# Hybrid attention and mixture-of-experts layer on one core: order of tables, low halves, norm rows, first weight loads, b2 and turns changed

## Chip, cores and metric

One core of one Trainium2 chip. The metric is device microseconds of one execution, the median of three runs. Engines: PE is TensorE, ACT is ScalarE, DVE is VectorE, POOL is GpSimd, SP is the engine that issues most DMAs.

## What is computed

512 tokens of width 1024, all in float32. First half: RMS norm, one projection to 2304 columns (q, k, v of two head groups), norm of q and k per head, windowed attention with sinks (group A) and dilated attention (group B), an output projection and the residual. Second half: RMS norm, a router, the four best of 32 experts per token.

```python
proj = rms_norm(x, attn_norm_g) @ w_in
x = x + concat([windowed_sink_gqa(..), dilated_attention(..)]) @ w_out
hf = rms_norm(x, ffn_norm_g)
top_v, top_i = lax.top_k(hf @ w_router + b_router, 4); gates = softmax(top_v)
# per expert e, for the tokens that chose it:
a = xg @ w1[e] + b1[e]; glu, lin = split(a)
act = min(glu, 7) * sigmoid(1.702 * glu) * (clip(lin, -7, 7) + 1)
y = act @ w2[e] + b2[e]          # times gate, added to x
```

## The kernel before

Every large product is made of three passes of fp32r matmuls: a high half of each operand is a rounded copy (made by ACT), the low half is the rest (made by DVE as a difference), and high x high, high x low and low x high are added up in PSUM.

**Projection.** `BLOCKS` are five ranges of columns, each in two halves over the depth: ten weight halves m = 0 to 9. `win_high(m)` (ACT) and `win_low(m)` (DVE) make the halves; the high ones lie in two pairs of buffers, `win_hi_first` for m < 4 and `win_hi` after. PE runs half m for four token tiles, and after each tile of the second half it turns a piece of the block before (`turn_piece`), whose scaled copy is made by ACT for even pieces and by DVE for odd ones (`copy_piece`). Two PSUM banks serve the pieces, so piece n waits for the copy of n - 2. DVE also reduces the squares of q and k, and ahead of the block loop it makes distance tables, three branch masks and the log table (L842 to L862), with `win_low(2)` between them, then `wr` and `tg`.

**Attention.** 64 units of scores, softmax, turning and values. Each set of 8 units of group A has a small exponential of the sinks (`sink_exp`).

**Output projection, norm, router.** Per token tile t: PE makes x1 in two halves, DVE adds the residual, ACT squares, DVE makes the variance, POOL the power -1/2, DVE `scale_hf(t)`, ACT issues the store of hf rows. PE turns x1 and makes the logits; DVE `choose(t)` takes the four best. Then slots of tokens per expert are counted, indices are cast (L1252), and POOL gathers the rows of expert 0 (`gather`, with a small `tick` instruction ahead of each indirect DMA). SP meanwhile issues b2 and weight loads as soon as the output projection is done.

**Experts.** An item is one expert with up to 96 tokens. Its first product has 8 chunks of w1 (1 MB, 12 matmuls each), its second 4 chunks of w2. The ring has 12 places in SBUF; SP reloads a place when PE has used it (`chunk_used`). ACT makes a chunk's high half 4 chunks ahead, DVE the low half 3 ahead, in its place. The order on PE per item i: bias rows (`add_bias`), chunks 0 to 7 of w1 of item i with `turn_act(i-1)` after chunk 0, slots of item i+2 after chunk 4, `turn_x(i+1)` after chunk 6, then the second product of item i-1. On DVE, with c the chunk: `lo_part`, then at c = 1 `act_low`, c = 7 `clamp_lin`, c = 8 `activate`, c = 9 `x_low` after `lo_part`. Item 0 has only a first product. In item 1, `spread_b2(t)` follows each of the chunks 0 to 3 (gates times b2, banks 4 and 5), DVE adds it to `acc` (L1231), clears `act_hi` and `act_lo`, and SP stores `acc` to the output, to which later items scatter. After the last item: `turn_act`, `act_high`, a fourth `lo_part`, `act_low`, the last second product in banks 4 and 5, scaling and scatter.

Here all 2048 choices fit 32 items.

## Time and profile before

| | |
|---|---|
| median of three runs | 1514.66 us (1514.60 to 1514.92) |
| profiled execution | 1529.6 us, span 1527.8 us |
| mean granted clock of PE | 0.970 |
| busy share: PE, DVE, ACT, POOL | 96%, 81%, 65%, 23% |
| longest groups | w_lo by DVE 860.6 us (384 of 2279 ns), w_hi by ACT 714.2 us (384 of 1909 ns) |
| chain of waits that ended last | PE 75%, DVE 2%, issue 1%, DMA, ACT and POOL under 1% |
| HBM read, written | 433.09 MB, 16.78 MB |

The profile's slices of the granted clock are at 9 of ten over the experts and fall to 6 in two places, around 153 to 191 us (attention) and 306 to 344 us (before the first expert). A granted clock of 0.50 is 1.2 GHz and 1.00 is 2.4 GHz. "Idle before" in brackets is the time an engine stood before an instruction, with what ended it.

### The profile page before, as it was taken

Reading aid. Unit: us, or ns where it says so; the run is one execution under the profiler, and the core shown is the slowest. Engines: PE = TensorE matmul, PEld = TensorE weight load, DVE = VectorE, ACT = ScalarE, POOL = GpSimd, SP = SyncE. Lnnn points to the kernel's source line nnn. Section 1 sums busy time; section 2 is a strip of 40 time slices with the busy share of each in tenths; the row PEclk is TensorE's granted clock in tenths of the full one; section 3 lists DMA queues with packets and bytes.
Section 4 is the critical chain, followed back from the end, with each engine's and each line's share of the span. In section 5 each row is a group of like instructions: output and inputs, shape, how many; then the busy total and the mean of one; then the engine's idle time right before and its main releaser. Section 6 shows DMA issues by size and latency. Waiting matters only on the chain.

```text
span 1527.8 us, 21171 instructions
## 1 busy us (share of the span) xinstructions
PE 1469.0 (96%) x7248; PEld 1188.2 (78%) x7248; DVE 1232.8 (81%) x1228; ACT 999.4 (65%) x848; POOL 355.0 (23%) x219
## 2 busy tenths in 40 slices
PE   6999999957999999999999999999999999999996
PEld 5887678845688888888888888888888888888885
DVE  6545455357799999999999899999999999999884
ACT  4444464144477777777777777777777777777773
POOL 1127272021022222222222222222222222222221
PEclk8999699968999999999999999999999999999998
DMA  7102003265799999999999999999999999999981
GB/s 266 56 1 111 1 1 118 104 252 187 284 390 382 369 371 372 370 359 377 375 377 377 369 378 364 377 372 375 375 369 374 364 374 364 377 371 381 374 310 22
DMA packets 89039, 450.31 MB, mean 295 GB/s; under 512 B 9024, under 2 KB 10064, under 8 KB 56240
## 3 DMA queue, kind: packets, MB, share of 16 engines
q1 hardware_dynamic: 81008, 421.84, 71.7%
q0 software_dynamic: 7392, 25.96, 7.3%
q10 hardware_dynamic: 608, 2.11, 0.3%
q8 instruction: 19, 0.31, 0.1%
q14 instruction: 12, 0.10, 0.0%
HBM read 433.09 MB, written 16.78 MB: 294 GB/s over the span
## 4 chain that ended last, share of the span: by engine, by line
PE 75%; DVE 2%; issue 1%; DMA 0%; ACT 0%; POOL 0%; DVEq 0%; POOLq 0%; ACTq 0%
PE ps L1513 69%; PE ps L1495 2%; PE ps L1525 1%; PE ps L1501 1%; PE ps L1477 1%; DVE w_lo L1176 1%; PE ps L1553 1%; DMA x_tok<-hf_rows,g_idx 0%; DVE lin L1196 0%; DVE x_lo L1181 0%; DVE act_lo L1186 0%; POOL out L524 0%; DVE act_tok L1201 0%; DVE acc L1231 0%; ACT sig L735 0%
## 5 line engine op out<-in xcount | busy, mean ns | idle before, releaser
L1176 DVE TENSOR_TENSOR w_lo<-w,w_hi 128x2048 fp32r<-128x2048 f32 x384 | 860.6, 2279 | 0.0
L715 ACT ACTIVATE w_hi<-w 128x2048 fp32r<-128x2048 f32 x384 | 714.2, 1909 | 103.4 <-PE ps L1513 97.2
L1513 PE MATMUL ps<-w_hi,x_hi 128*128 128x512 f32 x1024 | 290.1, 405 | 1.9 <-DVE x_lo L1181 1.9
L1513 PE MATMUL ps<-w_lo,x_hi 128*128 128x512 f32 x1024 | 276.9, 392 | 0.0
L1513 PE MATMUL ps<-w_hi,x_lo 128*128 128x512 f32 x1024 | 276.6, 392 | 0.0
L523 POOL TENSOR_TENSOR tick<-half_pow 128x1 f32<-128x1 f32 x32 | 160.6, 5018 | 446.6 <-ACT y_tok L751 446.6
L1513 PEld LDWEIGHTS ps<-w_lo,x_hi 128*128 128x128 f32 x1024 | 193.6, 189 | 42.1
L1513 PEld LDWEIGHTS ps<-w_hi,x_lo 128*128 128x128 f32 x1024 | 193.7, 189 | 41.9
L1513 PEld LDWEIGHTS ps<-w_hi,x_hi 128*128 128x128 f32 x1024 | 183.3, 190 | 47.7 <-issue 13.9
L1513 PE MATMUL ps<-w_hi,act_hi 128*128 128x512 f32 x512 | 160.9, 395 | 4.5 <-DVE act_lo L1186 4.5
L1513 PE MATMUL ps<-w_hi,act_lo 128*128 128x512 f32 x512 | 160.3, 394 | 0.0
L1513 PE MATMUL ps<-w_lo,act_hi 128*128 128x512 f32 x512 | 160.0, 394 | 0.0
L513 POOL TENSOR_TENSOR tick<-half_pow 128x1 f32<-128x1 f32 x34 | 13.4, 395 | 498.8 <-PE ps L1495 414.5
L730 ACT ACTIVATE arg<-ps,limit 96x1024 f32<-96x1024 f32 x32 | 35.6, 1113 | 141.3 <-PE ps L1513 141.3
L1191 DVE TENSOR_SCALAR lin<-ps 96x1024 f32<-96x1024 f32 x32 | 39.1, 1221 | 97.1 <-PE ps L1513 97.1
L1513 PEld LDWEIGHTS ps<-w_hi,act_hi 128*128 128x128 f32 x512 | 96.9, 189 | 26.3 <-issue 4.7
L1513 PEld LDWEIGHTS ps<-w_lo,act_hi 128*128 128x128 f32 x512 | 96.8, 189 | 22.3
L1513 PEld LDWEIGHTS ps<-w_hi,act_lo 128*128 128x128 f32 x512 | 96.8, 189 | 21.7
L1378 PEld LDWEIGHTS ps<-qkv,probs_t 128*128 128x128 f32 x416 | 54.1, 209 | 20.9 <-ACT probs_t L640 12.2
L633 ACT ACTIVATE probs<-probs,neg_max 128x512 f32<-128x512 f32 (+2 forms) x64 | 40.6, 635 | 42.7 <-DVE neg_max L922 23.6
L751 ACT ACTIVATE y_tok<-ps,s_gate 96x1024 f32<-96x1024 f32 x32 | 35.6, 1113 | 46.4 <-PE ps L1513 46.4
L1322 PE MATMUL ps<-w_lo,xt_hi 128*128 128x512 f32 (+1 forms) x160 | 60.7, 380 | 0.0
(243 smaller groups left out, 1540.3 us busy)
## 6 DMA issues: line engine op xcount, KB each, us to landing
w<-in_w SPq DMA_DIRECT2D x384, 1024.0 KB, 7.5
raw<-in_w_in SPq DMA_DIRECT2D x8, 1024.0 KB, 8.6
raw<-in_w_out SPq DMA_DIRECT2D x1, 4096.0 KB, 12.6
acc<-in_x SPq DMA_DIRECT2D x4, 512.0 KB, 5.4
hf_rows<-hf ACTq DMA_DIRECT2D x4, 512.0 KB, 4.5
out<-acc SPq DMA_DIRECT2D x4, 512.0 KB, 2.6
raw<-in_w_in SPq DMA_DIRECT2D x2, 512.0 KB, 8.5
x_tok<-hf_rows,g_idx POOLq DMA_INDIRECT x34, 8.1
```

The source lines that it names most:

```text
L523: pool.tensor_tensor(tick[:, 1:2], half_pow[:, 0:1], half_pow[:, 1:2], ALU.add).then_inc(scatter_open, 1)
L633: act.activation(probs[:, u % 4, 0:w], probs[:, u % 4, 0:w], ACT.Exp, scale=-1.0, bias=neg_max[:, u:u + 1], accum_out=den[:, u:u + 1]).the ...
L715: act.activation(w_hi[slot(i, c) % HR][:, :], ring[slot(i, c)][:, :], ACT.Copy).then_inc(hi_done, 1)
L730: act.activation(arg[:, :], bank(0, 2)[0:CAP, :], ACT.Relu, scale=-1.0, bias=limit[0:CAP, 0:1]).then_inc(arg_ready, 1)
L751: act.activation(y_tok[:, :], bank(4, 2)[0:CAP, :], ACT.Copy, scale=s_gate[:, 0:1]).then_inc(y_ready, 1)
L1176: dve.tensor_tensor(w_lo_at[slot(i, c)][:, :], at_c[:, :], w_hi[slot(i, c) % HR][:, :].bitcast(F32), ALU.subtract).then_inc(lo_done, 1)
L1191: dve.tensor_scalar(lin[:, :], bank(2, 2)[0:CAP, :], -LIMIT, 1.0, ALU.max, ALU.add).then_inc(lin_ready, 1)
L1322: last = pe.matmul(bank(g % 6)[:, 0:hi - lo], lhs[:, 4 * h + k, tokens_t], rhs[:, k, :], start=(h == 0 and k == 0 and n == 0), stop=(h == ...
L1378: last = pe.matmul(bank(6 + s)[:, (u % UN) * HD:(u % UN + 1) * HD], probs_t[:, u % 4, (k - k0) * P:(k - k0 + 1) * P], v, start=(k == k0), ...
L1477: last = pe.matmul(list_at(j), sel[:, t, :], tg[:, t, :], start=(t == 0), stop=(t == NT - 1))
L1495: last = pe.transpose(bank(6 + k // 4)[:, (k % 4) * CAP:(k % 4 + 1) * CAP], x_tok[:, k * P:(k + 1) * P], ident[0:CAP, 0:CAP])
L1513: last = pe.matmul(bank(b), lhs[:, k, :], rhs[:, cols], start=(begin and j == 0 and m == 0), stop=(end and j == len(pieces) - 1 and m == 2))
```

## The change

- Projection: `win_high(2)` on ACT and `win_low(2)` on DVE come directly after half 1; `win_hi_first` now serves m = 2 and 3 only. The tables of DVE go into the block loop: distances and two branches in block 1, the third branch and the log table in block 2, the small tables in block 3, each after `win_low(2b+2)`.
- `sink_exp` stands three units earlier.
- Norm of the last token tile: DVE multiplies x1 by the gain in two halves (`weigh_hf`), ACT scales by the norm and stores. The copy of x1 for the router comes after the variance and the second weighing.
- SP waits for the first gather before it issues b2 and the loads behind it.
- A one-column sigmoid on ACT after the exponential of the gates.
- Item 0: `x_high(1)` and `x_low(1)` come before the sigmoid and the clamp. `spread_b2` 0 and 1 follow item 0's first product, in banks 4 and 6; 2 and 3 follow chunks 0 and 1 of item 1. Only the padding columns of `act_hi` and `act_lo` are cleared.
- Every item from 1 on: `turn_act(i)` after the third chunk of the second product, with waits for `x_lo_done` and `act_ready`; `x_low(i+1)` before `lo_part` at c = 9.
- Tail: no turn, `act_high` and `act_low` write to `x_hi` and `x_lo`, `act_low` before the fourth `lo_part`; the last product uses banks 0 and 1.

```diff
@@ SP @@
             sp.wait_ge(out_done, 2 * NT)
+            sp.wait_ge(gathered, 16)
             sp.dma_start(b2_rows[:, :], b2[0]).then_inc(b2_in, 16)
@@ ACT @@
-                if m in (2, 3) or m >= 6:
+                if m >= 6:
                     wait_half_used(act, m - 2)
+                elif m >= 4:
+                    wait_half_used(act, m - 4)
...
             square_x(3)
+            win_high(2)
             act.wait_ge(rstd_x, NT)
...
-                if kind == "a" and u == 8:
-                    sink_exp(it, 0)
-                if it in (1, 2) and u == 0:
-                    sink_exp(it - 1, 1)
+                if kind == "a" and u % UN == 5:
+                    sink_exp(it, u // UN)
...
+            act.wait_ge(hf_weighed, 2)
+            act.wait_ge(rstd_1, NT)
+            act.activation(hf[:, NT - 1, :], hf[:, NT - 1, :], ACT.Copy, scale=stat[:, 7 + NT:8 + NT]).then_inc(hf_ready, 1)
+            store_hf(NT - 1)
...
-            store_hf(NT - 1)
             act.wait_ge(gap_ready, 1)
             act.activation(top_w[:, :, :], top_w[:, :, :], ACT.Exp).then_inc(gap_exp, 1)
+            act.activation(sig[:, 0:1], half_pow[0:CAP, 0:1], ACT.Sigmoid)
...
-                    if c == 7:
+                    if c == 7 and first:
+                        x_high(i + 1)
+                        sigmoid(i)
+                    elif c == 7:
                         sigmoid(i)
                         x_high(i + 1)
...
+            act_high(n_items - 1, x_hi)
             y_scale(n_items - 2, used(n_items - 1, CH - 1))
-            act_high(n_items - 1)
-            y_scale(n_items - 1, used(n_items, CH - W1C - 1))
+            y_scale(n_items - 1, used(n_items, CH - W1C - 1), 0)
@@ DVE @@
+            win_low(2)
+            head_gains()
...
                         win_low(2 * b + 2)
+                    if b == 1:
+                        distances()
+                        for window, dil in BRANCHES[:2]:
+                            branch(window, dil)
+                    elif b == 2:
+                        branch(*BRANCHES[2])
+                        log_table()
+                    elif b == 3:
+                        small_tables()
...
+            def weigh_hf(t, h):
+
+                cols = slice(h * 512, (h + 1) * 512)
+                dve.wait_ge(x1_done, 2 * t + h + 1)
+                dve.tensor_tensor(hf[:, t, cols], acc[:, t, cols], gain_b[:, cols], ALU.mult).then_inc(hf_weighed, 1)
...
+                if t == NT - 1:
+                    weigh_hf(t, 0)
                 residual(t, 1)
-                copy_x1(t)
-                variance(t)
-                if t < NT - 1:
+                if t == NT - 1:
+                    variance(t)
+                    weigh_hf(t, 1)
+                    copy_x1(t)
+                else:
+                    copy_x1(t)
+                    variance(t)
                     scale_hf(t)
             choose(NT - 1)
-            scale_hf(NT - 1)
...
+            def add_b2(t):
+                dve.wait_ge(b2_spread, t + 1)
+                dve.tensor_tensor(acc[:, t, :], bank(b2_bank(t), 2), acc[:, t, :], ALU.add).then_inc(b2_added, 1)
...
+                    if c == 9:
+                        x_low(i + 1)
+                    if second and c == 4:
+                        act_low(i - 1)
                     lo_part(i, c + LO_LEAD)
...
-                    if second and c < NT:
-                        dve.wait_ge(b2_spread, c + 1)
-                        dve.tensor_tensor(acc[:, c, :], bank(4, 2), acc[:, c, :], ALU.add).then_inc(b2_added, 1)
-                        if c == NT - 1:
-                            for tile in (act_hi, act_lo):
-                                dve.memset(tile[:, :, :].bitcast(F32), 0.0).then_inc(act_zeroed, 1)
-                    if c == (1 if not second else 4) and not first:
+                    if second and c < 2:
+                        add_b2(2 + c)
+                    if second and c == 1:
+                        for tile in (act_hi, act_lo):
+                            dve.memset(tile[:, :, CAP:].bitcast(F32), 0.0).then_inc(act_zeroed, 1)
+                    if c == 1 and not first and not second:
                         act_low(i - 1)
...
                     if c == 7:
+                        if first:
+                            x_low(i + 1)
                         clamp_lin(i)
                     if c == (7 if first else 8):
                         activate(i)
-                    if c == (7 if first else 9):
-                        x_low(i + 1)
+                    if first and c == 7:
+                        add_b2(0)
+                        add_b2(1)
...
+            act_low(n_items - 1, x_lo, x_hi)
             lo_part(n_items, LO_LEAD)
-            act_low(n_items - 1)
@@ PE @@
             def turn_act(i):
+                pe.wait_ge(act_ready, i + 1)
...
-                    chunk(i, c0_ + k, (4, 5), act_hi, act_lo, (2 * k, 2 * k + 1), k == 0, k == CH - W1C - 1)
+                    chunk(i, W1C + k, (4, 5), act_hi, act_lo, (2 * k, 2 * k + 1), k == 0, k == CH - W1C - 1)
+                    if k == 2:
+                        pe.wait_ge(x_lo_done, i + 2)
+                        turn_act(i)
...
+                if t == 1:
+                    pe.wait_ge(x_lo_done, 2)
+                elif t >= 2:
+                    pe.wait_ge(b2_added, 2 * t - 3)
...
             first_product(0, between_first)
+            spread_b2(0)
+            spread_b2(1)
...
-                    if k == 0:
+                    if isinstance(i, int) and k == 0:
+                        pe.wait_ge(b2_added, 2)
                         turn_act(i - 1)
-                    if isinstance(i, int) and k < NT:
-                        spread_b2(k)
+                    if isinstance(i, int) and k < 2:
+                        spread_b2(2 + k)
...
-            pe.wait_ge(x_lo_done, n_items + 1)
-            pe.wait_ge(act_ready, n_items)
-            turn_act(n_items - 1)
-            pe.wait_ge(y_ready, n_items - 1)
-            second_product(n_items, 0)
+            last_product(n_items)
```

## Rows read from the trace of the kernel before

**Rows 1.** Windows: busy us (instructions) of PE, PEld, DVE, ACT, POOL; clock, DMA share, GB/s.
```profile
500.00:1000.00 500.00, 500.00 (x2393) 406.96 (x2392) 456.41 (x350) 375.16 (x237) 106.96 (x57) 1.00 1.00 372
```
**Rows 2.** Chain that ended last: start us, us, what; last chunks of two first products.
```profile
409.00 13.85 PE ps L1513 x60
...
444.92 13.85 PE ps L1513 x60
```
**Rows 3.** Timeline of the projection: start us, us, engine, line, operation, idle before.
```profile
21.22 0.62 DVE L842 CAST tmp_a<-delta_i 128x896 f32<-128x896 int32 x1
...
27.90 0.63 DVE L850 TENSOR_SCALAR low_i<-delta_i 128x896 int32<-128x896 int32 x1
...
31.47 2.74 DVE L805 SCALAR_TENSOR_TENSOR w_lo<-raw,gain_c,win_hi_first 128x512 fp32r<-128x512 f32 x4
34.13 0.62 DVE L856 TENSOR_SCALAR logs<-tmp_a 128x896 f32<-128x896 f32 x1
...
38.24 0.42 DVE L864 TENSOR_TENSOR wr<-wr,gain_c 128x256 f32<-128x256 f32 x1
...
34.27 0.80 PE L1322 MATMUL ps<-win_hi_first,xt_hi 128*128 128x512 f32 x1 [7.88 <-DVE w_lo L805]
```
**Rows 4.** Windows with low and full clock, in projection and attention; columns as in rows 1.
```profile
34.00:40.00 6.00, 5.73 (x14) 4.48 (x15) 5.29 (x12) 1.04 (x4) 0.00 (x0) 0.50 0.01 1
42.00:50.00 8.00, 8.00 (x37) 6.63 (x36) 4.79 (x11) 2.85 (x5) 0.21 (x1) 1.00 0.08 12
146.00:158.00 12.00, 12.00 (x92) 9.08 (x90) 8.92 (x26) 6.37 (x22) 9.72 (x7) 1.00 0.01 2
162.00:186.00 24.00, 24.00 (x94) 17.71 (x95) 8.91 (x30) 8.65 (x26) 0.00 (x0) 0.50 0.00 1
```
**Rows 5.** Timeline of block 2 in the projection, DVE and ACT.
```profile
71.34 2.74 DVE L805 SCALAR_TENSOR_TENSOR w_lo<-raw,gain_c,win_hi 128x512 fp32r<-128x512 f32 x4 [1.02 <-ACT win_hi L580]
...
75.15 0.74 DVE L875 TENSOR_SCALAR qta<-ps,head_g 128x512 f32<-128x512 f32 x1
...
79.65 0.69 ACT L610 ACTIVATE qkv<-ps,stat 128x512 f32<-128x512 f32 x1 [1.36 <-PE ps L1322]
```
**Rows 6.** Timeline around the first gathers, and the landing times of all gathers.
```profile
315.61 0.15 DVE L1252 CAST g_idx<-ps 96x1 uint32<-96x1 f32 x1 [1.53 <-PE ps L1487]
...
320.39 0.19 POOL L513 TENSOR_TENSOR tick<-half_pow 128x1 f32<-128x1 f32 x1 [6.47 <-DMA hf_rows<-hf]
...
326.45 1.54 PE L1495 MATMUL ps<-ident,x_tok 96*128 96x96 f32 x8 [9.72 <-DMA x_tok<-hf_rows,g_idx]
...
339.07 4.49 POOL L513 TENSOR_TENSOR tick<-half_pow 128x1 f32<-128x1 f32 x1 [17.10 <-DVE g_idx L1110]
...
DMA to landing us min/median/max: 3.8/8.1/10.6
```
**Rows 7.** Timeline from expert 0 to expert 1.
```profile
365.62 1.28 ACT L735 ACT_TABLE_LOAD   x1
...
371.56 1.22 PE L1525 MATMUL ps<-bias_rows,bias_sel 64*128 64x512 f32 x4 [7.11 <-DVE x_lo L1181]
...
377.27 1.98 PE L1553 MATMUL ps<-b_rows,gate_e 32*128 32x512 f32 x4
...
400.31 0.84 PE L1477 MATMUL ps<-tg,sel 128*96 128x2 f32 x8 [3.52 <-DVE act_lo L1186]
```
**Rows 8.** Timeline of the tail.
```profile
1504.24 0.95 DVE L1186 TENSOR_TENSOR act_lo<-ps,act_hi 128x768 fp32r<-128x768 f32 x1
...
1505.43 0.79 PE L1513 MATMUL ps<-w_hi,act_hi 128*128 128x512 f32 x1 [4.52 <-DVE act_lo L1186]
```
**Rows 9.** Timeline of a steady period, DVE around the second product.
```profile
806.75 1.22 DVE L1191 TENSOR_SCALAR lin<-ps 96x1024 f32<-96x1024 f32 x1 [3.08 <-PE ps L1513]
...
811.33 1.22 DVE L1201 SCALAR_TENSOR_TENSOR act_tok<-ps,lin 96x1024 f32<-96x1024 f32 x1
...
814.67 0.95 DVE L1181 TENSOR_TENSOR x_lo<-ps,x_hi 128x768 fp32r<-128x768 f32 x1
```

More of the change, by code:

```diff
@@ L293, in win_high_of @@
         def win_high_of(m):
-            return half(win_hi_first if m < 4 else win_hi, m, 2)
+            return half(win_hi_first if m in (2, 3) else win_hi, m, 2)
         def wait_half_used(engine, m):
@@ L329, in list_at, with b2_bank @@
             return bank(5)[0:CAP, 400:402] if isinstance(j, int) and j < 2 else bank(6)[0:CAP, 0:2]
+        def b2_bank(t):
+            return 6 if t == 1 else 4
         def turned_tiles(tile):
@@ L839, in _ @@
-            dve.tensor_copy(ones_b[:, :], ones[:, :])
-            dve.tensor_copy(before_b[:, :], before[:, :]).then_inc(masks_ready, 1)
-            dve.wait_ge(delta_ready, 1)
-            step(dve.tensor_copy(tmp_a[:, :], delta_i[:, :]))
-            step(dve.scalar_tensor_tensor(out=dist[:, :], in0=tmp_a[:, :], scalar=-1.0, in1=tmp_a[:, :],
-                                          op0=ALU.mult, op1=ALU.max))
-            step(dve.tensor_scalar(logs[:, 0, :], dist[:, :], float(A_HALF), NEG, ALU.is_gt, ALU.mult))
@@ L846, in _, with head_gains @@
-            for n, (window, dil) in enumerate(BRANCHES):
+            def head_gains():
+                dve.wait_ge(head_turned, 1)
+                step(dve.tensor_copy(head_g[:, :], bank(6)[:, 0:4]))
+                for col in (0, 2):
+                    last = dve.tensor_scalar(head_g[:, col:col + 1], head_g[:, col:col + 1], HD ** -0.5, None, ALU.mult)
+                    if col == 0:
+                        step(last)
+                last.then_inc(head_ready, 1)
+            win_low(2)
@@ L847, in _, with distances, branch @@
+            def distances():
+                dve.wait_ge(delta_ready, 1)
+                step(dve.tensor_copy(tmp_a[:, :], delta_i[:, :]))
+                step(dve.scalar_tensor_tensor(out=dist[:, :], in0=tmp_a[:, :], scalar=-1.0, in1=tmp_a[:, :],
+                                              op0=ALU.mult, op1=ALU.max))
+                step(dve.tensor_scalar(logs[:, 0, :], dist[:, :], float(A_HALF), NEG, ALU.is_gt, ALU.mult))
+            def branch(window, dil):
                 if dil == 1:
@@ L1182, in x_low, with act_low @@
                                   ).then_inc(x_lo_done, 1)
-            def act_low(i):
+            def act_low(i, to=act_lo, high=act_hi):
                 dve.wait_ge(act_hi_done, i + 1)
-                dve.tensor_tensor(turned_tiles(act_lo), wide(6), turned_tiles(act_hi).bitcast(F32), ALU.subtract
+                dve.tensor_tensor(turned_tiles(to), wide(6), turned_tiles(high).bitcast(F32), ALU.subtract
                                   ).then_inc(act_lo_done, 1)
@@ L1537, in first_product, with second_product, last_product @@
                     between(k)
-            def second_product(i, c0_):
+            def second_product(i):
                 pe.wait_ge(act_lo_done, i)
                 for k in range(CH - W1C):
-                    chunk(i, c0_ + k, (4, 5), act_hi, act_lo, (2 * k, 2 * k + 1), k == 0, k == CH - W1C - 1)
+                    chunk(i, W1C + k, (4, 5), act_hi, act_lo, (2 * k, 2 * k + 1), k == 0, k == CH - W1C - 1)
+                    if k == 2:
+                        pe.wait_ge(x_lo_done, i + 2)
+                        turn_act(i)
+            def last_product(i):
+                pe.wait_ge(act_lo_done, i)
+                for k in range(CH - W1C):
+                    chunk(i, k, (0, 1), x_hi, x_lo, (2 * k, 2 * k + 1), k == 0, k == CH - W1C - 1)
             def spread_b2(t):
@@ L1549, in spread_b2 @@
                     pe.wait_ge(items_ready, 1)
-                else:
-                    pe.wait_ge(b2_added, t)
+                if t == 1:
+                    pe.wait_ge(x_lo_done, 2)
+                elif t >= 2:
+                    pe.wait_ge(b2_added, 2 * t - 3)
                 for n in range(2):
-                    last = pe.matmul(bank(4 + n), gate_e[:, t * P:(t + 1) * P], b2_rows[:, n * 512:(n + 1) * 512],
+                    last = pe.matmul(bank(b2_bank(t) + n), gate_e[:, t * P:(t + 1) * P], b2_rows[:, n * 512:(n + 1) * 512],
                                      start=True, stop=True)
```

55 lines of the change are left out of this document (26 added, 29 removed).

## Prediction

> **What bounds the kernel now.** I read the profile in this order: the windows of the long middle, the chain of waits, then the timeline wherever PE (TensorE) stands idle. The middle is 500 us of uninterrupted PE at full clock [rows 1]; DMA also shows a share of 1.00 there, but each load is issued when PE frees a slot, so PE leads. The chain gives the period: the last chunk of the first product starts at 409.00 and again at 444.92, so one expert costs 35.9 us [rows 2]. Nothing in the change takes a matmul out of that period. A gain can therefore come only from the places where PE waits, and there are five: 7.88 us in the projection [rows 3], 9.72 us before expert 0 [rows 6], 7.11 us after expert 0's first product and 3.52 us in expert 1 [rows 7], and 4.52 us before the last product [rows 8]. Idle time costs twice: the granted clock is 0.50 after it. In 34 to 40 PE does 14 matmuls in 6 us, in 42 to 50 it does 37 in 8, so those 14 were worth 3.0 us: 3.0 us lost [rows 4].
>
> All times below are those of the profiled execution, 1529.6 us with a span of 1527.8.
>
> **Part 1, low halves earlier.** Before, DVE (VectorE) runs distance and branch tables from 21.22 to 31.47 and then the low half 2 (2.74 us) that PE awaits; PE starts at 34.27 after 7.88 us idle, at half clock [rows 3]. Now half 2 stands ahead of the tables, and ScalarE makes its high half in a buffer of its own without waiting for PE. DVE reached its tables at 21.22, so with 2.74 us more ahead of them it has half 2 ready by 24 at the latest, and PE ends block 0 at 34.27 - 7.88 = 26.4 and goes straight on. Gross gain: 7.9 + 3.0 = 10.9 us.
>
> The tables move into the block loop. In block 1 they are 6.7 us (10.25 in all less 31.47 - 27.90 = 3.57 for the last branch), which begin once low half 4 is done, about 34, and end near 41. PE's first result of block 1 comes after 60 matmuls, 26.4 + 13.6 = 40.0, and ScalarE's copy and squares of it take over 1 us, so that costs nothing. In block 2 the last branch (3.57) and the log table (34.13 to 38.24: 4.11) stand behind low half 6. That half ends at 71.34 + 2.74 = 74.08 before, hence at 63.1 with all shifted by 10.9; the tables keep DVE until 70.8. Behind them in DVE's queue are a reduction and the scaled copy of turned piece 1 (0.69 and 0.74, 1.35 together as they overlap), done at 72.15. PE waits for that copy ahead of turned piece 3, which it reaches when it has finished token tile 2 of block 2: 79.65 before [rows 5], 68.65 now. So a **new stall of 3.5 us** appears where there was none. Such a stall is likely to bring the half clock: the 3.52 us one in expert 1 is near it in length, the 7.88 us one cost 3.0 us. I bound this between 0 and 3.0 and take 1.7. Net: 10.9 - 3.5 - 1.7 = **5.7 us** (4.4 to 7.4). The small tables (about 0.9 us) go into block 3, where DVE waits for PE anyway. GpSimd's bias tables need the logs only after the norms of all blocks, so they hide.
>
> **Part 2, last norm rows on ScalarE, weights behind the first gather.** Before, GpSimd's tick ahead of gather 0 waits 6.47 us for the stores of hf, until 320.39, though the indices were cast at 315.61; the gather is under a queue of weight loads and PE gets x_tok at 326.45 [rows 6]. Now the gain is multiplied in by DVE before the norm is known, ScalarE scales and stores some 2.6 us sooner, and no weight load stands in the queues. The store then ends before the index. The index itself comes later by about 0.5 us, since DVE weighs and squares ahead of the copy that the router needs: 316.2. The gather takes 3.8 us when nothing else moves (the minimum of its 34 landings) [rows 6]. That gives 320.2, or 6.2 us less.
>
> But GpSimd's tick does not run beside DVE's split of weights: at 339.07, right after a g_idx cast, the tick lasts 4.49 us, just as long as the two splits DVE had begun [rows 6]. Here too a split follows the index cast directly, one of 2.28 us. So the gather starts near 318.6 and lands near 322.5: a gain of **3.9 us** (3.5 to 6.2). The Trainium skill (SBUF — State Buffer, "two separate sides") says that a GpSimd instruction and a DVE one with two SBUF inputs exclude each other for the whole instruction; without that rule the sum would be 2.3 us better. The row at 339.07 agrees with it.
>
> Loads now held back: SP queues b2, two chunks of expert 0 and the loads of expert 1 behind the wait for the gather. ScalarE needs chunk 6 about 8 us after the gather and then one chunk each 3.5 us. The DMA moves 372 GB/s in the loop [rows 1], so 1 MB takes 2.8 us: chunk 6 is there after some 5 us, each next one 2.8 later. Cost nothing, with 3 us to spare.
>
> **Part 3, b2 between experts.** Before, PE stops at 364.45 and starts the bias rows at 371.56 [rows 7]. The chain there is relu, table load (1.28, at 365.62), sigmoid, two DVE products, x_lo. Now the table is loaded far ahead by a small sigmoid (saves 1.3), and x_high, x_low run before the clamp instead of after (saves 0.9): 2.2 us. The Trainium skill (ScalarE: Activation LUTs, "What ACT_TABLE_LOAD costs") gives 2.66 us for a switch; by that the gain would be 1.4 us larger, but the sigmoid starts 1.3 us late here and not 2.66.
>
> Two of the four spreads of b2 (1.9 us each, from 377.27 [rows 7]: 1.98 for the four instructions) go into that hole, so PE is idle for about 1 us in place of 7.1 and keeps its clock: 3.8 us and about 1.4 of clock. In expert 1 the other two spreads stay. The adds on DVE are then done after chunk 2, not 3; only the padding columns are cleared in place of two whole tiles; act_high is no longer held behind them. I laid the new order out with chunks of 2.72 us (60 matmuls in 13.85 is 0.23 each), spreads of 1.91, turns of 0.66 and DVE splits of 2.28: bias at 369.35, chunk 0 done 372.9, turns 373.5, spread 375.4, chunks 1 and 2 with the last spread between done 382.8, chunks 3 and 4 done 388.2; act_low is done at 388.3, so the 3.52 us wait vanishes [rows 7]; last chunk starts at 395.0. Before it started at 409.00 [rows 2]. **14.0 us** (12 to 15), which contains the 2.2 and all the rest. Late next there is the DVE split of chunk 7 (390.6), with 4 us to spare.
>
> **Part 4, turns in the second product.** Per expert the 0.66 us of turns only change places. They now wait for act_tok and x_low. In a steady period the clamp starts at 806.75, 0.4 us after the second product; act_tok is ready at 811.33 + 1.22 = 812.55; x_low ran at 814.67 and moves ahead of a 2.28 us split, to 812.5 to 813.4 [rows 9]. PE finishes chunk 2 of the second product at 806.3 + 3 x 2.77 = 814.6. Slack 1.2 us, so **0** in the loop. ScalarE's act_high comes earlier, where nobody waits.
>
> **Part 5, the tail.** Before, act_lo starts at 1504.24 behind the third and fourth split, PE starts the last product at 1505.43 after 4.52 us idle and runs half-clocked at first [rows 8]. Now the turn is done in the loop, act_high goes to x_hi at once, and act_low stands ahead of the fourth split: 1502.4 to 1503.3. PE starts 2.1 us earlier. The idle time is about 3 us; the clock loss, 2.9 us before (48 matmuls took 14.1 for 11.1), I put at 1.9. Together **3.1 us** (2.1 to 5.0).
>
> **Sum:** 5.7 + 3.9 + 14.0 + 0 + 3.1 = 26.7 us; from 1529.6 that gives 1502.9 for a profiled execution. The median of the timed runs stands 14.9 us below the profiled one. Part of that may be one stretch: from 162 to 186 the attention runs at half clock, 94 matmuls in 24 us against 92 in 12 us just before [rows 4], a loss of some 12 us. Whether timed runs have it no row can say. If the offset stays, the time is 1514.7 - 26.7 = **1488.0 us**.
>
> **Rivals.**
> A. The half-clock stretch of the attention is in the timed runs and goes, since everything lies 5.7 us earlier: 1488 - 12 = 1476. For it: it begins after a short pause, and what one short pause brings may as well not come. Against: the same pause still comes, as the attention's own order is kept but for four small exponentials. 0.15.
> B. It is not in the timed runs, and comes: 1500. 0.15.
> C. Slower than before: the turns inside the second product come too early and PE waits in each of 31 periods. It needs x_low or act_tok later by 1.2 us than worked out; from then each us costs 31 us. At 0.9 us of wait per period the whole gain is gone; at 1.1 the time is 1488 + 34 = 1522. For it: x_low in its old place would have been 1.0 us late. Against: rows 9. 0.03.
> D. The projection does not gain: its tables only change the place where PE waits, with a second stall in block 1 or the clock low for longer: 1488 + 6 = 1494. 0.07.
> E. The b2 part gives half, as DVE's splits are then the bound in expert 1: 1495. 0.05.
> F. Within 0.2% of before by several of these at once: 0.01.
> The forecast has 0.54.
>
> **How the numbers follow.** 0.2% is 3.0 us, about what a measurement of this kernel can tell from no change. Faster: all but C and F, 0.96. Same 0.01, slower 0.03. The bounds of the parts alone give 1481 to 1493 (their ends do not all meet); reaching over A's and B's near ends, the range is 1476 to 1499.
>
> **What would show it.** PE without a gap near 26, a gap of about 3.5 us on turned piece 3 in block 2, waiting for qta from DVE; tick of gather 0 over 2 us long; no table load near 365; four b2 spreads in two pairs; act_high in expert 1 not behind a memset; a period still 35.9; PE's wait before the last product near 3 us. Wrong if the period differs, if the stall in block 2 is missing, or if the offset between profiled and timed run changes by much.

## The result and the profile after

The changed kernel takes 1513.15 us in the median of twelve executions. The kernel before, timed beside it on the same chip, takes 1516.84; the two medians differ by 0.24%. The ratio of the fast executions is 0.9883 (95% interval 0.9852 to 0.9913), but it leaves out six of the twelve of the changed kernel, which are long by waits in the loop and not by a low clock (0.979 to 0.985), so it flatters the change. So the change brings next to nothing, far from the 1488.0 of the prediction; the median lies 14 us above the range. The single executions say more than the median: they are spread between 1490.37 and 1533.19, over 43 us; the twelve of the kernel before lie between 1514.60 and 1529.66, five of them within 0.5 us of the lowest.

The profiled execution took 1526.51 us, with a span of 1524.7, against 1529.6 before. Its page, with the groups that changed most (busy us, mean ns of one | idle time of the engine just before, and what ended it):

```profile
DMA 29%; issue 24%; PE 16%; DVE 6%; ACT 2%; POOL 1%; DVEq 0%; POOLq 0%; ACTq 0%
...
L529 POOL TENSOR_TENSOR tick<-half_pow 128x1 f32<-128x1 f32 x32 | 266.2, 8318 | 474.5 <-ACT y_tok L762 474.5
...
L530 POOL DMA_INDIRECT out<-y_tok,s_idx x32 | 259.8, 8120 | 5.4 <-issue 5.4
...
L1260 DVE COPY s_idx<-hist_idx 96x1 uint32 (+1 forms) x32 | 4.8, 150 | 126.8 <-DMA out<-y_tok,s_idx 126.8
```

The first line is the chain that ended last, by engine. PE has 16% of it, DMA 29%: a transfer that moves 96 rows per expert is now on the path. The third and fourth lines say which: the copy of the scatter's indices on DVE waited 126.8 us in all for the scatter before it, and the issue of that scatter on GpSimd lasts 8.1 us on average. The windows of the stall in block 2, of the long middle, and of the hole after expert 0, with the columns of [rows 1]:

```profile
70.00:74.00 4.00, 1.61 (x6) 1.55 (x7) 3.91 (x6) 0.69 (x1) 0.00 (x0) 0.65 0.02 4
74.00:78.00 4.00, 4.00 (x11) 3.03 (x11) 0.26 (x1) 0.00 (x0) 0.00 (x0) 0.50 0.00 0
...
500.00:1000.00 500.00, 487.96 (x2324) 393.73 (x2324) 445.23 (x338) 363.17 (x231) 263.42 (x54) 1.00 0.98 362
...
346.00:348.00 2.00, 1.99 (x4) 0.66 (x4) 1.83 (x2) 2.00 (x2) 0.00 (x0) 0.92 1.03 424
348.00:350.00 2.00, 0.31 (x3) 0.17 (x2) 1.97 (x3) 2.00 (x2) 0.00 (x0) 0.50 0.73 250
...
352.00:354.00 2.00, 2.00 (x6) 1.58 (x5) 2.00 (x1) 0.00 (x0) 0.00 (x0) 0.50 1.00 403
```

In [rows 1] PE was busy for all of the 500 us; now 12 us are missing in them, and GpSimd is busy for 263 us in place of 107. One period of the loop (timeline; start us, us, engine, line) shows how the two belong together:

```profile
788.67 0.15 DVE L1260 COPY s_idx<-hist_idx 96x1 uint32 x1 [4.24 <-DMA out<-y_tok,s_idx]
...
788.84 1.21 DVE L1235 TENSOR_SCALAR lin<-ps 96x1024 f32<-96x1024 f32 x1
...
794.56 0.94 DVE L1225 TENSOR_TENSOR x_lo<-ps,x_hi 128x768 fp32r<-128x768 f32 x1
...
795.56 0.88 PE L1556 MATMUL ps<-ident,act_tok 96*128 96x96 f32 x8 [0.98 <-DVE x_lo L1225]
...
800.72 8.92 POOL L529 TENSOR_TENSOR tick<-half_pow 128x1 f32<-128x1 f32 x1 [15.15 <-ACT y_tok L762]
809.79 8.47 POOL L530 DMA_INDIRECT out<-y_tok,s_idx  x1 [0.15 <-issue]
```

DVE stands at the copy of the indices until 788.67. The clamp (L1235) is queued behind it, then the two products and x_lo, and PE, whose turns now stand inside the second product, waits 0.98 us for x_lo. The next such copy ends its wait at 825.86: 37.2 us, where the period was 35.9 [rows 2]. In all PE waits 25.4 us for x_lo at the turns, in 28 places. The view of the issue's line (duration in ns: min/median/max) adds who waited and how long a scatter takes to land:

```profile
L530 POOL DMA_INDIRECT out<-y_tok,s_idx x32: 1439/8458/11592, 399.1 to 1518.7; - x32
...
  DVE s_idx L1260: 126.8, 31
...
DMA to landing us min/median/max: 5.2/15.8/18.8
```

In the kernel before the same view has

```profile
L524 POOL DMA_INDIRECT out<-y_tok,s_idx x32: 1435/1441/1508, 429.7 to 1521.8; - x32
...
  DVE s_idx L1216: 4.7, 1
...
DMA to landing us min/median/max: 5.2/9.4/11.1
```

The median issue is 7.0 us longer and the median landing comes 6.4 us later: the delay is in the issue, not in the transfer behind it.

### The profile page after: what moved, and what is told of

Same layout as the page of the kernel before. It is cut to its first block, busy times and chain, and to the rows that moved or that the text cites. A ratio compares the mean times of both kernels' runs of the same rounds, so it can differ in the third digit from the quotient of the medians.

```text
span 1524.7 us, 21235 instructions
## 1 busy us (share of the span) xinstructions
PE 1459.2 (96%) x7248; PEld 1175.9 (77%) x7248; DVE 1232.6 (81%) x1229; ACT 999.0 (66%) x850; POOL 697.8 (46%) x219
## 3 DMA queue, kind: packets, MB, share of 16 engines
q10 hardware_dynamic: 608, 2.11, 0.3%
## 4 chain that ended last, share of the span: by engine, by line
DMA 29%; issue 24%; PE 16%; DVE 6%; ACT 2%; POOL 1%; DVEq 0%; POOLq 0%; ACTq 0%
DMA out<-y_tok,s_idx 29%; PE ps L1568 13%; DVE lin L1240 2%; ACT y_tok L762 2%; DVE x_lo L1225 2%; PE ps L1556 2%; POOL tick L529 1%; DVE w_lo L1220 1%; PE ps L1549 0%; DMA x_tok<-hf_rows,g_idx 0%; PE ps L1619 0%; PE ps L1531 0%; DVE lin L1235 0%; DVE act_tok L1245 0%; DVE s_gate L1261 0%
## 5 line engine op out<-in xcount | busy, mean ns | idle before, releaser
L529 POOL TENSOR_TENSOR tick<-half_pow 128x1 f32<-128x1 f32 x32 | 266.2, 8318 | 474.5 <-ACT y_tok L762 474.5
L1568 PE MATMUL ps<-w_lo,x_hi 128*128 128x512 f32 x1040 | 282.0, 393 | 0.0
L1568 PE MATMUL ps<-w_hi,x_lo 128*128 128x512 f32 x1040 | 281.4, 392 | 0.0
L530 POOL DMA_INDIRECT out<-y_tok,s_idx x32 | 259.8, 8120 | 5.4 <-issue 5.4
L1568 PEld LDWEIGHTS ps<-w_hi,x_hi 128*128 128x128 f32 x1040 | 189.0, 190 | 52.4 <-issue 12.8
L1568 PE MATMUL ps<-w_lo,act_hi 128*128 128x512 f32 x496 | 154.6, 393 | 0.0
L1568 PE MATMUL ps<-w_hi,act_lo 128*128 128x512 f32 x496 | 154.5, 393 | 0.0
L1260 DVE COPY s_idx<-hist_idx 96x1 uint32 (+1 forms) x32 | 4.8, 150 | 126.8 <-DMA out<-y_tok,s_idx 126.8
L1568 PEld LDWEIGHTS ps<-w_hi,act_hi 128*128 128x128 f32 x496 | 90.9, 188 | 18.2
L519 POOL TENSOR_TENSOR tick<-half_pow 128x1 f32<-128x1 f32 x34 | 36.1, 1063 | 146.2 <-PE ps L1549 75.2
L1432 PEld LDWEIGHTS ps<-qkv,probs_t 128*128 128x128 f32 x416 | 48.8, 191 | 17.7 <-ACT probs_t L649 14.8
```

Source lines behind the costliest of these rows:

```text
L519: pool.tensor_tensor(tick[:, 0:1], half_pow[:, 0:1], half_pow[:, 1:2], ALU.add).then_inc(gather_open, 1)
L529: pool.tensor_tensor(tick[:, 1:2], half_pow[:, 0:1], half_pow[:, 1:2], ALU.add).then_inc(scatter_open, 1)
L530: pool.indirect_dma_start(out[0], bass.IndirectOffsetOnAxis(ap=s_idx[:, 0:1], axis=0), y_tok[:, :], None, compute_op=ALU.add).then_inc(sca ...
L1432: last = pe.matmul(bank(6 + s)[:, (u % UN) * HD:(u % UN + 1) * HD], probs_t[:, u % 4, (k - k0) * P:(k - k0 + 1) * P], v, start=(k == k0), ...
L1568: last = pe.matmul(bank(b), lhs[:, k, :], rhs[:, cols], start=(begin and j == 0 and m == 0), stop=(end and j == len(pieces) - 1 and m == 2))
```

## The experiments

Eleven more runs were made, one of them of the changed kernel again. They fall into three comparisons, each with the kernel before timed beside it: the first four below (the kernel before has a median of 1522.67 us and 1515.31 in its quickest execution), then act_low done twice, the projection and the split behind the gates (1516.91 and 1514.30), then the rest (1520.12 and 1514.76). The theories: **S**, the scatter lands late because GpSimd's issue is held by DVE's splits, and DVE waits for it ahead of the clamp; **O**, x_low is late by the program's order, whatever the scatter does; **L**, the scatter is slow from the load on the DMA.

### The changed kernel again

> The changed kernel, unchanged, timed beside the three others. Theory S (late scatter): VectorE stands 4.2 us in each expert at the copy of the scatter's indices, until the scatter before has landed, and the clamp, the product and x_low behind it come 1.2 us late, so the period is 37.05 us in place of 35.9; the scatter is late because GpSimd's tick and its issue (8.9 and 8.5 us) are held by VectorE's splits of the weights, which is decided by tens of nanoseconds; so the times should spread between about 1490 (issue of 1.5 us in all periods) and about 1527. Theory O (order): x_low comes too late by the program's order whatever the scatter does; then every execution should be near 1515 to 1527 and no profile should show a period of 35.9. Theory L (load): the scatter is slow since its transfer shares the DMA with the loads of the weights; then the issue on GpSimd would be short and only the landing long.

1505.15 to 1536.51 us in twelve executions, median 1519.48, beside 1522.67 for the kernel before (ratio 0.9952, 0.9913 to 0.9991). None came near the 1490 that S allows. In its profile thirty of the 32 issues of the scatter are slow (first 11.59 us, then 8.46; the two behind the loop take 1.44), as in the first. That times go down to 1505 speaks against O, and issues of 8.46 us against L, which expects short ones.

### The scatter's copy behind x_low

> The changed kernel with one thing moved: VectorE copies the scatter's indices and gates after x_low (chunk 9) in place of ahead of the clamp (chunk 7). The issue of the scatter stays as slow as it is. Theory S: the wait for the scatter before has 7 us more, so the clamp starts with the end of the first product, PE does not wait at the turn, period 35.9 us, 1487 to 1492 in all executions. Theory O: PE still waits about 1 us at the turn in each expert, 1515 to 1527. Theory L: as S.

```diff
                     if c == 9:
                         x_low(i + 1)
+                        scatter_rows(i - 1)
...
-                    if c == 7 and not first:
-                        scatter_rows(i - 1)
```

1493.84 us, and six executions between 1493.54 and 1498.96: ratio 0.9822 (0.9784 to 0.9859); that is 2 us above the 1487 to 1492 expected. O is out: x_low in its new place is early enough. L predicted the same here, so it needed another run. The expectation had the issue as slow as before; it is half as long, 4.20 us for 8.46, so the scatter also lands earlier here, after 11.6 us in the median for 15.8. The profile shows:

```profile
791.83 0.94 DVE L1230 TENSOR_TENSOR act_lo<-ps,act_hi 128x768 fp32r<-128x768 f32 x1
...
792.69 2.27 DVE L1220 TENSOR_TENSOR w_lo<-w,w_hi 128x2048 fp32r<-128x2048 f32 x1
794.89 0.16 DVE L1144 COPY tg<-gate_t 128x4 f32 x1
...
792.11 4.21 POOL L530 DMA_INDIRECT out<-y_tok,s_idx  x1 [0.15 <-issue]
```

The issue ends at 796.32, that is 1.43 us after DVE's copy of tg at 794.89, the first instruction behind the split that has not two operands in SBUF; and 1.44 us is what the issue takes where nothing holds it. The slow issue of the changed kernel (809.79, 8.47) ends at 818.26, 1.41 us after the casts that follow three splits at 816.85. The first one ends 1.47 us after the casts at 409.18, though a copy of tg stood between, which did not let it through:

```profile
399.06 11.59 POOL L530 DMA_INDIRECT out<-y_tok,s_idx  x1 [0.15 <-issue]
...
401.83 0.16 DVE L1144 COPY tg<-gate_t 128x4 f32 x1
```

### The turns back in the first product

> The changed kernel with part 4 alone undone: the turns of act_tok stand behind the first chunk of the next first product, x_low behind the split of chunk 9, the copy of the scatter's indices ahead of the clamp as in both kernels. Theory S: the order of VectorE around the scatter is that of the kernel before (y scaled at the same place against the splits, act_low after four splits), so the issue should be near 1.5 us, period 35.9, 1491 to 1496 (the tail loses some 1 to 3 us of its gain). Theory O: the same. Theory L: still slow, 1515 to 1527, since the loads are the same.

```diff
                     if isinstance(i, int) and k == 0:
                         pe.wait_ge(b2_added, 2)
+                    if k == 0:
                         turn_act(i - 1)
...
-                    if k == 2:
-                        pe.wait_ge(x_lo_done, i + 2)
-                        turn_act(i)
```

(x_low back behind the split, and the last turn ahead of the last product.) 1494.83 us, 1493.68 to 1504.87. The period is 35.9 and all issues are quick, with the same loads on the DMA, which is against L:

```profile
L530 POOL DMA_INDIRECT out<-y_tok,s_idx x32: 1434/1440/1508, 399.0 to 1487.9; - x32
```

Beside the version with the scatter's copy later (1493.54 in its quickest execution, 1493.84 in the median) it also prices part 4: nothing in the loop, and at most 1 us in the tail.

### The turns alone, on the kernel before

> The kernel before with part 4 alone: turns inside the second product, x_low ahead of the split of chunk 9. Theory S: GpSimd's issue of the scatter goes slow (above 8 us in all or part of the periods), period up to 37.05, time 1514.7 - 1 (the turn at the end is gone) up to 1550. Theory O: period 37.05 in every execution, about 1548. My forecast of 0 for part 4: 1513 to 1515.

(The loop's part of the diff alone.) 1542.22 us, 1528.14 to 1550.69; ratio 1.013 (1.008 to 1.018). Part 4 by itself makes the kernel slower, and neither the 1513 to 1515 of the forecast nor the 1548 in every execution of O is what came. Its profile holds two neighbouring experts that are alike to 0.01 us and end differently:

```profile
453.26 11.54 POOL L524 DMA_INDIRECT out<-y_tok,s_idx  x1 [0.15 <-issue]
...
489.11 1.44 POOL L524 DMA_INDIRECT out<-y_tok,s_idx  x1 [0.15 <-issue]
...
452.97 0.95 DVE L1186 TENSOR_TENSOR act_lo<-ps,act_hi 128x768 fp32r<-128x768 f32 x1
453.84 2.28 DVE L1176 TENSOR_TENSOR w_lo<-w,w_hi 128x2048 fp32r<-128x2048 f32 x1
...
488.82 0.94 DVE L1186 TENSOR_TENSOR act_lo<-ps,act_hi 128x768 fp32r<-128x768 f32 x1
489.69 2.27 DVE L1176 TENSOR_TENSOR w_lo<-w,w_hi 128x2048 fp32r<-128x2048 f32 x1
```

Both issues begin 0.29 us after the start of act_lo and 0.58 us before the next split. One gets through in that gap, the other does not, nor at the copy of tg behind the split, and takes 11.54. In the kernel before and in the one with the turns back the same gap of 0.58 us is there too, and every issue in the loop gets through. Up to 991 us slow and quick ones alternate without a pattern (8 of 17 are quick); from 1030.61 on all in the loop are slow: DVE now waits for the scatter in each expert, which shifts its splits against y_tok, the tick takes 8.9 us, past act_lo, and the delay repeats itself. That the moment at which an execution falls into this is what spreads its time fits 1528.14 here, the quickest of six, with the second half slow; for the changed kernel it is not shown, as no profile of a quick execution of it exists.

### act_low done twice

> The changed kernel with its copy of the scatter's indices where it was (ahead of the clamp), and act_low done twice in the loop (the same values), so that VectorE reads one operand from PSUM for 1.8 us in one stretch in place of 0.9. Theory S: GpSimd's issue, which begins when the tick is let through at act_low, finds 1.5 us in place of 0.58 without a split: 1.4 to 1.5 us in all 31, no wait for the scatter, period 35.9, 1490 to 1492 in all executions, though VectorE does 0.9 us more per expert. If the slow issue has to do with the DMA or the number of rows and not with what VectorE does, nothing changes: 1500 to 1535, spread.

```diff
+                        dve.wait_ge(act_hi_done, i)
+                        dve.tensor_tensor(turned_tiles(act_lo), wide(6), turned_tiles(act_hi).bitcast(F32),
+                                          ALU.subtract).then_inc(low_once, 1)
+                        dve.wait_ge(low_once, i - 1)
                         act_low(i - 1)
```

1493.99 us, 1491.18 to 1503.28, with the scatter's copy still ahead of the clamp. The page has

```profile
L531 POOL DMA_INDIRECT out<-y_tok,s_idx x32 | 46.3, 1448 | 5.4 <-issue 5.4
```

All issues are quick, since the gap is 1.5 us. DVE does 0.9 us more per expert, and the median is 19 to 25 us below those of the changed kernel. Only DVE's work differs, so this settles S against L. The expected 1490 to 1492 in all executions did not come: two of six took 1503, with a mean clock of 0.977 (see the projection below).

### The turns one chunk later

> The changed kernel with the turns of act_tok behind the fourth chunk of the second product in place of the third; the scatter's copy stays ahead of the clamp, so the issue may be slow. My step on part 4 said that a slack of 1.2 us hides the wait; the late scatter took 2.2 us. One chunk more gives 2.77 us: if PE's wait for x_low is all that the late scatter costs, the period is 35.9 in every execution whether the issue is quick or slow, 1490 to 1494. If the late scatter costs in another way too (the clamp late, ScalarE's copies late), the spread of 1490 to 1527 stays.

```diff
-                    if k == 2:
+                    if k == 3:
                         pe.wait_ge(x_lo_done, i + 2)
```

1490.92 us, 1490.39 to 1495.98. The scatter is still late (issues of 8.46 us, DVE waits 97.9 us in 31 places for 126.8), and yet PE does not wait at the turn:

```profile
813.02 0.15 DVE L1260 COPY s_idx<-hist_idx 96x1 uint32 x1 [2.84 <-DMA out<-y_tok,s_idx]
...
818.92 0.94 DVE L1225 TENSOR_TENSOR x_lo<-ps,x_hi 128x768 fp32r<-128x768 f32 x1
...
820.83 0.82 PE L1556 MATMUL ps<-ident,act_tok 96*128 96x96 f32 x8
```

Behind the third chunk, done at 818.06, PE would have waited 1.8 us for x_lo, which is done at 819.86. So the late scatter costs nothing but PE's wait for x_lo, and it was the slack in part 4 of the prediction that decided.

### The kernel before with a wider tick

> The kernel before with one thing added: the tick ahead of the scatter adds 128 columns in place of 1, so the scatter's issue begins 0.1 to 0.3 us later against VectorE's act_low. Theory S: its quick issue hangs on the last hundreds of nanoseconds of act_low, so now all issues take 8 to 12 us in place of 1.45. What this costs shows who needs the scatter: in the kernel before, x_low has some 1.8 us to spare ahead of the next first product (PE takes its turns there), so a clamp 1.2 us late is hidden and the time stays within 3 us of before (1514.3 in its quickest executions); if the late scatter costs in itself, 1.1 us in each of 31 periods, 1548. If the issue's length does not hang on the moment: issues of 1.45 and an unchanged time.

```diff
-                pool.tensor_tensor(tick[:, 1:2], half_pow[:, 0:1], half_pow[:, 1:2], ALU.add).then_inc(scatter_open, 1)
+                pool.tensor_tensor(tick_wide[:, :], ones[:, :], ones[:, :], ALU.add).then_inc(scatter_open, 1)
```

1525.04 us, 1514.91 to 1529.67 but for one execution of 1547.56, the profiled one; ratio 1.0022 (0.9994 to 1.0051). Thirty of 32 issues are now slow:

```profile
L525 POOL DMA_INDIRECT out<-y_tok,s_idx x32 | 264.9, 8277 | 5.8 <-issue 5.8
...
PE ps L1526 <- DVE x_lo L1182: 16.8, 18, 7.1
...
789.14 11.44 POOL L524 TENSOR_TENSOR tick_wide<-ones 128x128 f32<-128x128 f32 x1 [12.48 <-ACT y_tok L752]
```

At the first scatter the edit does what was planned: the tick takes 5.44 us for 5.24, the issue begins 0.35 us before the next split instead of 0.58, and takes 11.37. After that it does more than planned: the ticks last 10.7 us in the median (5.2 before) and end behind act_low, so most issues do not meet its gap at all. A tick longer by 127 columns was enough: the kernel before stood right beside the slow scatter, and could mostly afford it: DVE waits 104 us in the profiled execution, PE for x_lo 16.8 us in 18 times, of which 7.1 are the wait after expert 0 that was always there. That is 0.6 us in each of the other 17, not 1.0 in each of 31, and 9.7 of the 18 us by which this execution is longer than the profiled one of the kernel before; the rest is not explained. "Within 3 us" holds for the quickest executions and not for all.

### The projection

> The version with the scatter's copy later (1493.84 us), part 1 undone: projection as in the kernel before. Part 1 was read as 4.4 us from the two profiles (the output weights' load is issued at 125.80 in place of 130.22), so 1498 to 1499 in the quickest execution. Rival A of the prediction: the half clock stretch of the attention (12 us) is in some executions of the kernel before and goes with part 1; then about half of the executions should stand near 1510 with a lower granted clock (0.97 in place of 0.98). If it was the four small exponentials in the attention or something else that took it away, all stay near 1498.

> The version with the scatter's copy later (1493.84 us, its profiled run 1493.83), and the last branch and the log table moved from block 2, where they stand ahead of a copy of q that PE needs, to block 1: the branch (3.6 us) behind the first token tile's sums, the log table (4.3 us) into the 3.3 us that VectorE waits for GpSimd's power. My step 'new stall of 3.5 us plus clock' in block 2: PE waits 3.6 us at the turn there and runs at 0.63 to 0.5 afterwards; without it 3.6 + 2 to 3 = 5 to 6.5 us less, 1487.5 to 1489. Rival: the norms of block 1 come 1 us late, GpSimd's tables with them, or the stall moves to block 1 (my rival D): 1490 to 1494.

```diff
                     elif b == 2:
-                        branch(*BRANCHES[2])
-                        log_table()
...
+                        if b == 1 and t == 0:
+                            branch(*BRANCHES[2])
...
                     win_low(2 * b + 3)
+                    if b == 1:
+                        log_table()
```

Undone: 1503.17 us, 1495.63 to 1512.39. With the tables in block 1: 1486.05, 1485.63 to 1496.81. The quickest executions are 1495.63 without part 1 and 1485.63 with it and without its stall: 10.0 us in one comparison. Part 1 as built lies between them. In the same comparison the version with act_low twice has it and takes 1491.18 in its quickest execution, which gives 4.4 us to part 1 and 5.5 to its stall. The profiles, by the moment at which the load of the output weights is issued, have 128.07 without part 1, 122.29 with it as built (scatter's copy later) and 117.58 without the stall: 5.8 and 4.7 us. So the stall cost about the 5 to 6.5 expected, and part 1 as built is worth 4.4 to 5.8. The whole distance to the version with the scatter's copy later (1493.54) is larger, 7.9 us, but 3.5 us between those two profiles arise behind the first gather, where the kernels do not differ: with PE at a clock of 0.85 from 310 to 340 in the one and 1.00 from 306 to 335 in the other. The windows show the second thing that this run was for, the attention at half clock:

```profile
160.00:190.00 30.00, 30.00 (x134) 21.70 (x134) 12.27 (x40) 11.53 (x35) 0.00 (x0) 0.59 0.00 1
```

for part 1 undone (1510.23 us), and with the tables in block 1

```profile
160.00:190.00 30.00, 30.00 (x218) 22.59 (x217) 17.81 (x49) 20.30 (x51) 13.97 (x7) 1.00 0.01 1
```

84 matmuls more in the same 30 us. Four of ten executions without part 1 stand at 1510 to 1512 with a mean clock of 0.973 to 0.974, the others at 0.98 or more. But the version with act_low twice, which has part 1, ran twice in six at 1503 with 0.977 and has 0.67 in this window. So the half clock comes in some executions with part 1 and without it; that part 1 makes it rarer is not shown.

### The split behind the gates

> The version with the tables in block 1, and the split of the first chunk of weights behind the gates instead of directly behind the cast of g_idx. If GpSimd's tick of 2.11 us is held by that split and by nothing else, the tick takes about 0.2 us, the gather starts 1.9 us earlier and PE turns x 1.9 us earlier: 1.9 us (to 3 with clock) less than the version with the tables in block 1. If the tick waits for the store of hf or for its own cost, nothing changes; if the gates' products (two operands in SBUF, 0.7 us) hold it, about 1 us.

```diff
+            gates()
             lo_part(0, 0)
-            gates()
+            x_low(0)
             count_more()
-            x_low(0)
```

(x_low also goes ahead of count_more.) 1486.26 us, with 1484.52 in the quickest against 1485.63; the medians, 1486.26 and 1486.05, do not show a gain. The tick:

```profile
291.44 0.20 POOL L519 TENSOR_TENSOR tick<-half_pow 128x1 f32<-128x1 f32 x1 [4.57 <-DVE g_idx L1306]
292.27 1.33 POOL L520 DMA_INDIRECT x_tok<-hf_rows,g_idx  x1 [0.63 <-POOL tick L519]
```

It takes 0.20 us in place of 2.11: the split held it. 0.6 us of that went into a gap ahead of the issue, where DVE works on the gates. Of the 1.9 us expected 1.1 came in the quickest executions. This version, 1.02 times as fast as the kernel before (ratio 0.9792, 0.9754 to 0.9831), is with the one with the tables in block 1 the fastest measured.

### The b2 part undone

> The version with the split behind the gates (1484.5 us in its quickest executions), part 3 undone: no early sigmoid, x_high and x_low of expert 1 behind the clamp, all four b2 spreads inside expert 1, whole tiles cleared. My prediction put part 3 at 14.0 us; the two profiles gave 10.2 between the gather and the first chunk that repeats. If the profiles are right: 1494 to 1496; if the prediction is right and the rest was lost elsewhere: 1498 to 1499.

1497.11 us, quickest 1494.70: 10.2 us above the version it is made from, 10.9 in the medians. That bears out the 10.2 of the first two profiles and not the 14.0, with some play: from PE's first turn of x to the last chunk of expert 1's first product this run's profile has 12.5 us more than that of the version it is made from (296.22 to 380.83 against 297.00 to 369.11), and is shorter elsewhere. PE (bias rows, then the first turn), for b2 undone and then for the version with it:

```profile
341.45 1.22 PE L1573 MATMUL ps<-bias_rows,bias_sel 64*128 64x512 f32 x4 [7.11 <-DVE x_lo L1222]
...
347.15 0.82 PE L1549 MATMUL ps<-ident,act_tok 96*128 96x96 f32 x8
```

```profile
340.75 1.22 PE L1580 MATMUL ps<-bias_rows,bias_sel 64*128 64x512 f32 x4 [1.52 <-DVE act_tok L1246]
...
346.28 0.83 PE L1556 MATMUL ps<-ident,act_tok 96*128 96x96 f32 x8
```

From bias to turn 5.70 us and 5.53, where full clock gives 3.4 (bias 0.66 and a chunk of 2.72): the two spreads in the hole did not keep the clock.

## Why the prediction was wrong, point by point

**Part 4 failed**, in the sentence "Slack 1.2 us, so 0 in the loop". The order on PE and DVE was read rightly (the slack itself a little short: the second product begins at 806.55 and not 806.3, and its third chunk ends at 814.99, 1.6 us behind x_lo at 813.4), and with the scatter's copy later part 4 does cost 0. But nothing makes the clamp, from which the sum starts, begin right behind the second product's start: DVE's copy of the indices stands ahead of it and waits for the scatter before, and I took that wait as free since the trace showed it once. There it landed at most 11.1 us after its issue at 824.64, 3.6 us ahead of the copy at 839.37, and that hung on an issue of 1.44 us that fitted into a gap of 0.58. With the issue at 8.5 the clamp starts at 788.84, 2.7 us after the second product (786.13) in place of 0.2 (806.75 after 806.55); the slack takes 1.6 of these 2.5 us, and PE waits 1.0. From the last chunk of expert 1's first product (378.34) to the start of the last second product (1489.15) it is 31.2 us more than before (409.00 to 1488.64), over 30 periods. That is rival C, in its place and at its price: I put it at 1522 and 0.03. The profiled execution has it in full: 1529.6 less the 21.5 us of the other parts and the 12.7 of the attention (both below), plus 31.2, is 1526.6, and 1526.5 was measured. That the shorter executions have less of it is likely, but no profile of one is there. The trace had the warning, in part 2 of the prediction: a tick on GpSimd takes as long as the splits that DVE has begun. I used it for the gather and not for the scatter, the same pair of instructions 31 times.

**Part 1**, 5.7: 4.4 here (the load of the output weights is issued at 125.80 in place of 130.22), 5.8 in another pair of profiles. PE runs past 26 without a gap, and the stall is there, 3.56 us at the turned piece (72.39) for the predicted 3.5. The clock came out larger in this execution: 0.65 from 70 to 74 and 0.50 to 78, about 2.9 for 1.7; from 66 to 84 it is 0.81 here and 0.91 in the version with the scatter's copy later. Rival D is out.

**Part 2**, 3.9: 3.3. The tick of gather 0 lasts 2.11 us for the predicted 2.28, PE gets x_tok at 305.99.

**Part 3**, 14.0: 10.2, in these profiles and in the quickest executions with and without it. These rows of the profile after have the reasons:

```profile
343.99 4.19 PE L1619 MATMUL ps<-b_rows,gate_e 32*128 32x512 f32 x8
...
349.87 1.22 PE L1580 MATMUL ps<-bias_rows,bias_sel 64*128 64x512 f32 x4 [1.69 <-DVE act_tok L1245]
...
355.48 0.82 PE L1556 MATMUL ps<-ident,act_tok 96*128 96x96 f32 x8
...
344.15 0.81 ACT L734 ACTIVATE x_hi<-ps 128x768 fp32r<-128x768 f32 x1 [9.29 <-PE ps L1568]
344.86 1.10 ACT L741 ACTIVATE arg<-ps,limit 96x1024 f32<-96x1024 f32 x1
```

From the end of the first product to the bias it is 5.9 us where I had 4.9: x_high must wait for the last chunk of expert 0, which reads x_hi, and so it stands ahead of the relu on ScalarE and costs the 0.8 that I had counted as a gain of 0.9. Then "keeps its clock" failed: the granted clock is 0.92 in 346 to 348, with PE busy on the spreads, and 0.50 from there to 354; bias to turn takes 5.6 for 3.4. These two are 3.2 of the 3.8 missing; the rest lies between that turn and the last chunk of expert 1 (355.48 to 378.34). The table load is gone, the 3.52 us wait of [rows 7] too, and act_high is behind no memset.

**Part 5**, 3.1: 3.6 (PE starts the last product at 1503.62 after 2.56 us idle for 4.52 [rows 8], and y_tok comes 27.4 us after the start of the last second product, 31.0 before).

**The attention**: the stretch at half clock of [rows 4] is missing in the profile after, 12.7 us. It comes in some executions of the kernel before and of versions of the changed one, and is most of the 14.9 us by which the profiled 1529.6 stood above the median that I started from.

Outside the loop the parts give 21.5 for the 26.7 predicted, 1493 us; the quickest execution has 1490.37. So without the failing step the time would have been inside the range and some 5 us above the forecast. Of the signs that the prediction named, the period of 35.9 us is the one that did not come.

The rule of the Trainium skill that part 2 quotes (SBUF — State Buffer, "two separate sides") would have pointed to the failing step. The same page has, under "Who interferes with whom", that a DVE instruction with two inputs in SBUF contends with a GpSimd instruction that reads SBUF. The traces agree for the tick (0.20 us free, up to 8.9 beside splits in the changed kernel) and show it for the issue of an indirect scatter too, 1.44 us free and 8.5 or 11.5 beside splits.

## What to carry to other kernels

An operation that the profile shows without a wait may still be close to one: before moving a consumer nearer to it, look up what every instruction queued ahead of it waits for, and what could make that later. The longest of the 32 landings, 11.1 us, still left 3.6 us here; what mattered was that the issue ahead of it had only just fitted into a gap. Where GpSimd issues transfers beside a DVE that runs two-operand splits back to back, give it a gap as long as its issue (here 1.5 us, with which all 32 were quick), or take everything that waits for the landing out of the short path. And when times scatter by 3% between executions, look for a delay that feeds itself before averaging it away.

## What was not expected of the hardware

An indirect scatter's issue of 1.44 us, once held, ends 1.41 to 1.47 us after the start of a DVE instruction that has not two operands in SBUF, however long it had waited, but not always the first such: the copy of tg lets it through at 794.89 in one version and not at 401.83 in the changed kernel. With the same gap of 0.58 us, in time equal to 0.01, it gets through in some experts and not in others. Why a tick that begins at 800.72 passes the act_lo at 806.44, when one that begins earlier against the splits is let through by it (787.29 to 791.96 with act_lo at 791.83, in the version with the scatter's copy later), is open, and so is what made the clock fall while the spreads ran.
